# A new unit order, separate raw slots for gate and own units, and the gates' lower halves on VectorE

## The edit

- `BETWEEN` changes from (5, 5, 6, 2, ...) to (8, 0, 4, 4, 4, ...): own units between the gate units. The first gate unit moves from place 25 to place 20, and the last unit of the stage is now a gate unit.
- Gate units get two raw slots of their own, own units four; ScalarE issues the loads in the order in which slots come free.
- GpSimd makes the lower halves of the 12 pair units only; those of the 20 gate units are made by VectorE, one instruction of 128 x 1024 each, at the places that `lo_until` sets.
- The score steps (`STEP_AT`) have new places, head 7's one or two token tiles (`kt`) earlier; the ada work has a new `PLAN`: 98 units in the heads stage and 30 behind it.
- Head 3 uses `gates_1` too, `v_sq`, `bs` and `gates_1` move in memory, and ScalarE's tasks get new places.

```diff
--- before.py
+++ after.py
@@ -84,14 +84,14 @@
 
 
 
-BETWEEN = (5, 5, 6, 2, 2, 2, 2, 3, 3, 2, 3, 3, 2, 2, 2, 2, 2, 2, 2, 2, 2)
+BETWEEN = (8, 0, 4, 4, 4, 4, 4, 4, 3, 3, 2, 3, 3, 2, 3, 3, 2, 3, 3, 2)
 
 
 def stream_order():
 
     own = iter([("own", n, i) for n in range(len(OWN_GROUPS)) for i in range(8)])
     gates = iter([("gate", h, d, half) for h in range(2, HEADS) for d in ((0, 1) if h >= RASTER_HEADS else (1,)) for half in range(2)])
-    order = [("pair", i) for i in range(PAIR_UNITS)] + [next(own) for _ in range(8)]
+    order = [("pair", i) for i in range(PAIR_UNITS)]
     for between in BETWEEN:
         order += [next(own) for _ in range(between)]
         order += [gate for gate in (next(gates, None),) if gate]
@@ -124,24 +124,24 @@
 LAST_SPLIT = SPLIT[-1]
 
 
-STEP_AT = {}
-_b2, _b3 = ([gate_at(h, 1, half) for half in range(2)] for h in (2, 3))
-_f4, _b4, _f5 = [gate_at(4, 0, half) for half in range(2)], [gate_at(4, 1, half) for half in range(2)], gate_at(5, 0, 0)
-STEP_AT[0] = [(_b2[0], 5), (_b2[0], 7)] + [(_b2[0] + i, 0) for i in (1, 2, 3, 4, 5)] + [(_b2[1], 2)]
-STEP_AT[1] = [(_b2[1] + i, 0) for i in (3, 4, 5, 6)] + [(_b3[0], 1), (_b3[0], 3), (_b3[0], 5), (_b3[0], 7)]
-STEP_AT[2] = [(_b3[1], 7), (_f4[0], 1), (_f4[0], 3), (_f4[0], 5), (_f4[0], 7), (_f4[1], 1), (_f4[1], 3), (_f4[1], 5)]
-STEP_AT[3] = [(_b4[0], 4), (_b4[0], 6), (_b4[1], 0), (_b4[1], 2), (_b4[1], 4), (_b4[1], 6), (_f5, 0), (_f5, 2)]
-for _h in range(4, HEADS - 1):
-    _b = [gate_at(_h + 1, 1, half) for half in range(2)]
-    STEP_AT[_h] = [(_b[0], 0), (_b[0], 2), (_b[0], 4), (_b[0], 6), (_b[1], 0), (_b[1], 2), (_b[1], 4), (_b[1], 6)]
-STEP_AT[7] = [(U_VALUES + _kt // 2, _kt % 2) for _kt in (4, 5, 6, 7, 8, 9, 10, 12)]
+STEP_AT = {
+    0: [(21, 0), (21, 4), (21, 6), (22, 0), (24, 0), (26, 0), (26, 3), (26, 5)],
+    1: [(30, 0), (31, 4), (31, 6), (32, 0), (34, 0), (36, 1), (36, 3), (36, 5)],
+    2: [(40, 0), (41, 4), (41, 6), (42, 0), (44, 0), (46, 1), (46, 3), (46, 5)],
+    3: [(50, 0), (51, 4), (51, 6), (52, 0), (54, 0), (55, 1), (55, 4), (55, 6)],
+    4: [(61, 0), (62, 7), (65, 0), (66, 2), (66, 5), (67, 0), (70, 1), (70, 3)],
+    5: [(73, 3), (77, 0), (77, 3), (77, 6), (79, 0), (81, 2), (81, 5), (81, 7)],
+    6: [(87, 0), (88, 6), (90, 0), (92, 2), (92, 5), (93, 0), (95, 1), (95, 3)],
+    7: [(97, 0), (98, 0), (98, 1), (99, 0), (99, 1), (100, 0), (100, 1), (101, 0)],
+}
+assert all(u in GATE_OF or k == 0 or u >= U_VALUES for at in STEP_AT.values() for u, k in at)
 S_FAR = STEPS
 
 
 
 PLAN = (
-    (10, 0, 0, (0, 1, 1, 1, 1, 1, 1), 2), (0, 0, 1, (1, 1, 1, 1, 0, 1, 1), 2), (0, 0, 2, (1, 1, 2, 1, 2, 1, 1), 1), (1, 0, 2, (1, 1, 1, 2, 1, 2, 1), 0),
-    (0, 1, 4, (1, 1, 1, 1, 1, 1, 1), 0), (0, 1, 4, (1, 1, 1, 1, 1, 1, 1), 0), (0, 1, 4, (1, 1, 1, 1, 1, 1, 1), 1), (1, 1, 3, (2, 2, 2, 2, 2, 2, 2), 3))
+    (7, 0, 0, (1,) * 7, 1), (0, 0, 1, (1,) * 7, 1), (0, 0, 1, (1,) * 7, 1), (0, 0, 1, (1,) * 7, 1),
+    (2, 1, 3, (1,) * 7, 0), (1, 1, 3, (1,) * 7, 0), (1, 1, 3, (1,) * 7, 0), (1, 1, 3, (2,) * 7, 0))
 ADA_PLAN = []
 for _h in range(HEADS):
     _at = STEP_AT[_h]
@@ -163,14 +163,16 @@
     return min((u for u in GATE_OF if u > own_end(n)), default=None)
 
 
-def ring1_place(u):
-
-    return u if u < PAIR_UNITS else u - EARLY
+OWN_PLACE = {u: i for i, u in enumerate(u for u in OWN_OF if u >= PAIR_UNITS + EARLY)}
 
 
 def slot_of(u):
 
-    return (u - U_VALUES) % 3 + VALUES_SLOT if u >= U_VALUES else ring1_place(u) % RAW1
+    if u >= U_VALUES:
+        return (u - U_VALUES) % 3
+    if u < PAIR_UNITS:
+        return u % RAW1
+    return 2 + OWN_PLACE[u] % 4 if u in OWN_OF else SPLIT_INDEX[u] % 2
 
 
 def times_before(u):
@@ -182,15 +184,10 @@
     return max((v for v in range(u) if not PAIR_UNITS <= v < PAIR_UNITS + EARLY and slot_of(v) == slot_of(u)), default=None)
 
 
-VALUES_SLOT = 0
-
-
-def ring1_unit(place):
-    return place if place < PAIR_UNITS else place + EARLY
-
-
 
 U_SCALAR = PAIR_UNITS + EARLY + RAW1
+
+SCALAR_LOADS = sorted(range(U_SCALAR, U_OUT), key=user_before)
 
 RING_BEHIND = {4: 1, 7: 1, 10: 1, 13: 1, 16: 1}
 AT_LAST_HEAD = PLACES.index(("level", HEADS - 1, 0))
@@ -278,7 +275,7 @@
         tot = work("tot", 56.5, [P, 2, 128])
         score = work("score", 57.5, [P, 4, OWN])
 
-        gates_1 = work("gates_1", 59, [P, 2 * SEQ + CTX])
+        gates_1 = work("gates_1", 65, [P, 2 * SEQ + CTX])
         p_sb = work("p_sb", 71, [P, 2, 4 * OWN])
         u_tmp0 = work("u_tmp0", 73, [P, 4, OWN])
         u_tmp1 = own_sb[:, 0:4 * OWN].rearrange("p (h t) -> p h t", t=OWN)
@@ -290,8 +287,8 @@
         o_in = work("o_in", 20, [P, 2, 6 * 4 * OWN])
         vg = work("vg", 26, [P, UNIT])
         ws = work("ws", 30, [P, HEADS, OWN])
-        v_sq = work("v_sq", 65, [P, UNIT])
-        bs = work("bs", 69, [P, HEADS, OWN])
+        v_sq = work("v_sq", 36, [P, UNIT])
+        bs = work("bs", 71, [P, HEADS, OWN])
 
 
         def ring2_slot(what):
@@ -388,7 +385,7 @@
             return ring2[(u - U_RING2) % RAW2][:]
 
         def lo_of(u):
-            return lo1[:, ring1_place(u) % RAW1]
+            return lo1[:, slot_of(u)]
 
         def hi_of(u):
             return hi1[:, SPLIT_INDEX[u] % HI1]
@@ -500,7 +497,8 @@
                     load_unit(u)
             for m in range(ADA_SLOTS):
                 load_ada(m)
-            for u in range(PAIR_UNITS, U_SCALAR):
+
+            for u in [18, 19, 20] + list(range(PAIR_UNITS, 18)) + [21, 22, 23]:
                 load_unit(u)
             ahead = U_OUT
             for m in range(ADA_SLOTS, 2 * ADA_COLUMNS):
@@ -525,7 +523,7 @@
 
         @block.gpsimd
         def _(pool):
-            for u in SPLIT:
+            for u in range(PAIR_UNITS):
                 pool.wait_ge(hi_done, SPLIT_INDEX[u] + 1)
                 for half in (slice(0, HALF), slice(HALF, UNIT)):
                     pool.tensor_tensor(lo_of(u)[:, half], raw_of(u)[:, half], hi_of(u)[:, half].bitcast(F32), ALU.subtract).then_inc(lo_done, 1)
@@ -576,12 +574,12 @@
                         hi(u)
                 tokens_hi(kt)
 
-            next_load = U_SCALAR
+            next_load = 0
 
             def load_next():
 
                 nonlocal next_load
-                u = next_load
+                u = SCALAR_LOADS[next_load]
                 gate = gate_unit(u)
                 act.wait_ge(unit_used, user_before(u) + 1)
                 act.dma_start(raw_of(u), w_gates[gate] if gate is not None else w_stream[stream_unit(u)]).then_inc(landed(u)[0], 16)
@@ -589,7 +587,7 @@
 
             def loads_before(end):
 
-                while next_load < U_OUT and user_before(next_load) < end:
+                while next_load < len(SCALAR_LOADS) and user_before(SCALAR_LOADS[next_load]) < end:
                     load_next()
 
             def keep_own(n):
@@ -629,13 +627,14 @@
                     loads_before(gate_at(h, d, 1))
                 act.wait_ge(unit_used, (PAIR_UNITS - 1 if first_phase else gate_at(h, d, 1)) + 1)
                 if h == 1:
-                    act.wait_ge(unit_used, PAIR_UNITS + EARLY)
+                    act.wait_ge(unit_used, PAIR_UNITS + 3)
                 elif h:
-                    act.wait_ge(prep_done, 1 if h == 2 else h)
+
+                    act.wait_ge(prep_done, h - 1 if h <= RASTER_HEADS else h)
                 elif d == 0:
                     act.wait_ge(lb_ready, 1)
                 fwd, bwd, bwd_ctx = PAIR_BANKS[h] if first_phase else (B_F, B_B, B_CB[:, 0:CTX])
-                if h == 1:
+                if h in (1, 3):
                     pairs = [(gates_1[:, SEQ:2 * SEQ], bwd[:]), (gates_1[:, 2 * SEQ:], bwd_ctx)] if d else [(gates_1[:, 0:SEQ], fwd[:])]
                 elif d == 0 and not column(h):
                     pairs = [(gates[:, 1], fwd[:])]
@@ -728,39 +727,50 @@
                     after(u, keep_own, n)
                     after(u, own_result, n)
 
-            after(PAIR_UNITS, gate, 0, 0)
-            after(PAIR_UNITS, gate, 0, 1)
-            own_tasks(0, own_end(0) + 1)
-            after(own_end(0) + 1, gate, 1, 0)
-            after(own_end(0) + 1, gate, 1, 1)
-            own_tasks(1, gate_at(2, 1, 1))
-            after(gate_at(2, 1, 1), gate, 2, 0)
-            after(gate_at(2, 1, 1), keep_scores, 0)
-            after(gate_at(2, 1, 1) + 1, gate, 2, 1)
-            own_tasks(2, gate_at(3, 1, 0))
-            after(gate_at(3, 1, 1), keep_scores, 1)
-            after(gate_at(4, 0, 0), gate, 3, 0)
-            after(gate_at(4, 0, 0), gate, 3, 1)
-            after(gate_at(4, 0, 1), gmlp_root)
-            after(gate_at(4, 0, 1), keep_scores, 2)
-            for h in range(RASTER_HEADS, HEADS):
-                after(gate_at(h, 1, 1 if h == RASTER_HEADS else 0), gate, h, 0)
-                if h < HEADS - 1:
-                    after(gate_at(h + 1, 0, 0), gate, h, 1)
-                    after(gate_at(h + 1, 0, 0), keep_scores, h - 1)
-            for n in range(3, 7):
-                own_tasks(n, next_gate(n))
```

(70 more changed lines are left out.)

## The computation

```python
sh1, sc1, g1, sh2, sc2, g2 = adaln(c, w_ada[layer], b_ada[layer])      # silu(c) @ w_ada + b
h_lat = modulate(rms_norm(x, norm1_gain[layer]), sh1, sc1)
h_ctx = modulate(rms_norm(ctx, norm1_gain[layer]), csh1, csc1)
# token_mixer
lat = jnp.split(h_lat @ w_in, cuts, axis=-1)          # u, v, q, i, f_fwd, f_bwd, g
cx = jnp.split(h_ctx @ w_in, cuts, axis=-1)
a_lat = gmlp_group(lat[0], lat[1], w_s, b_s, v_gain)
b_lat, b_ctx = hgrn2_group(lat[2:], cx[2:], lb, o_gain, rows, with_ctx)
# hgrn2_group: gates of both directions over all tokens, heads 4 to 7 in column order
f = lbd + (1 - lbd) * jax.nn.sigmoid(z)
k = 1 - f
out = hgrn2_chunk_scan(q, k, v, log f)
# back in the layer
x = x + g1[:, None, :] * (mix_lat @ w_out[layer])
h = modulate(rms_norm(x, norm2_gain[layer]), sh2, sc2)
x = x + g2[:, None, :] * squared_relu_mlp(h, w_ff1[layer], w_ff2[layer])
```

## Baseline

| what | value |
|---|---|
| time, median of 3 runs | 1096.09 us (1094.23 to 1097.52) |
| profiled execution's own time | 1098.57 us |
| its span, slowest core (of 8: 1078.5 to 1096.8) | 1096.8 us |
| busy PE, DVE, ACT, POOL | 82%, 41%, 19%, 9% |
| DMA over the span | 293 GB/s, 321.81 MB |
| longest part of the chain that ended last | DMA ring<-in_w_stream 34% |

### Its profile

One profiled execution on the slowest core, in us unless ns is written; L12 is line 12 of the kernel. 1 busy time (PEld: TensorE's weight loads), 2 busy tenths in 40 slices (PEclk: granted clock), 3 DMA queues, 4 the chain that ended last, 5 costly groups with the idle time before them and its releaser, 6 DMA issues.

```text
span 1096.8 us, 12597 instructions; the slowest of 8 cores (1078.5 to 1096.8 us)
## 1 busy us (share of the span) xinstructions
PE 899.7 (82%) x5060; PEld 525.7 (48%) x5060; DVE 445.8 (41%) x900; ACT 205.0 (19%) x340; POOL 101.3 (9%) x68
## 2 busy tenths in 40 slices
PE   0399999779688989999999999887777776767676
PEld 0167765556466767778899872422212121212121
DVE  4635653867777777877774421300000000000001
ACT  5422332211311303130534210100000000000000
POOL 0213330211202212131000000000000000000000
PEclk9989998899898999999999998899999999999998
DMA  9999999888576786878488999999999999999996
GB/s 286 335 309 312 340 328 302 265 283 252 173 269 230 231 268 220 261 257 278 135 277 289 303 315 332 330 336 329 333 338 326 339 326 336 334 324 338 334 326 234
DMA packets 89098, 321.81 MB, mean 293 GB/s; under 512 B 11728, under 2 KB 11856, under 8 KB 88272
## 3 DMA queue, kind: packets, MB, share of 16 engines
q1 hardware_dynamic: 76368, 274.87, 76.3%
q10 hardware_dynamic: 12672, 46.14, 12.6%
HBM read 320.45 MB, written 0.52 MB: 293 GB/s over the span
## 4 chain that ended last, share of the span: by engine, by line
DMA 38%; PE 28%; DVE 8%; issue 2%; SPq 1%; ACT 0%; DVEq 0%
DMA ring<-in_w_stream 34%; PE bank L1293 5%; DMA ada_w<-in_w_adat 4%; PE bank L1395 3%; DVE ada_w L898 3%; PE bank L1396 2%; PE bank L1397 2%; PE bank L1440 2%; PE bank L1426 2%; PE bank L1441 2%; PE bank L1442 2%; PE bank L1317 2%; PE bank L1456 2%; SPq L485 1%; PE bank L1494 1%
## 5 line engine op out<-in xcount | busy, mean ns | idle before, releaser
L898 DVE SCALAR_TENSOR_TENSOR ada_w<-ada_w,c_row 128x1024 f32<-128x1024 f32 x128 | 166.8, 1315 | 85.4 <-DMA ada_w<-in_w_adat 85.1
L1293 PE MATMUL bank<-ring,hid 128*64 128x512 f32 x512 | 136.5, 622 | 52.7 <-DMA ring<-in_w_stream 52.5
L1293 PE MATMUL bank<-ring,xs 128*64 128x512 f32 x512 | 133.5, 624 | 37.7 <-DMA ring<-in_w_stream 34.3
L531 POOL TENSOR_TENSOR lo<-raw,hi 128x512 fp32r<-128x512 f32 x64 | 101.1, 1599 | 401.1 <-ACT hi L562 401.1
L1395 PE MATMUL bank<-hl,hi 128*128 128x512 f32 x320 | 118.4, 370 | 5.3 <-POOL lo L531 5.3
L1396 PE MATMUL bank<-hl,hi 128*128 128x512 f32 x320 | 112.0, 350 | 0.0
L1397 PE MATMUL bank<-hl,lo 128*128 128x512 f32 x320 | 111.8, 349 | 0.0
L1293 PEld LDWEIGHTS bank<-ring,hid 128*64 128x64 f32 x512 | 26.5, 136 | 156.9 <-DMA ring<-in_w_stream 154.2
L1293 PEld LDWEIGHTS bank<-ring,xs 128*64 128x64 f32 x512 | 29.1, 138 | 129.1 <-DMA ring<-in_w_stream 110.4
L1177 DVE TENSOR_TENSOR hid<-squares 128x256 f32<-128x256 f32 x16 | 6.8, 426 | 191.4 <-ACT squares L712 191.4
L1167 DVE SCALAR_TENSOR_TENSOR x<-bank,mod,x 128x64 f32<-128x64 f32 x16 | 3.4, 278 | 190.3 <-PE bank L1494 190.3
(11 more groups left out here) (180 smaller groups left out, 1154.6 us busy)
## 6 DMA issues: line engine op xcount, KB each, us to landing
ring<-in_w_stream SPq DMA_DIRECT2D x288, 512.0 KB, 18.9
ada_w<-in_w_adat SPq DMA_DIRECT2D x128, 512.0 KB, 6.3
raw<-in_w_stream ACTq DMA_DIRECT2D x68, 512.0 KB, 6.9
ada_w<-in_w_ada SPq DMA_DIRECT2D x64, 512.0 KB, 10.2
raw<-in_w_gates ACTq DMA_DIRECT2D x20, 512.0 KB, 7.0
x_all<-in_xt SPq DMA_DIRECT2D x4, 1536.0 KB, 16.7
raw<-in_w_gates SPq DMA_DIRECT2D x12, 512.0 KB, 13.6
early<-in_w_stream SPq DMA_DIRECT2D x6, 512.0 KB, 12.7
```

The lines of the kernel that those rows point to most:

```text
L531: pool.tensor_tensor(lo_of(u)[:, half], raw_of(u)[:, half], hi_of(u)[:, half].bitcast(F32), ALU.subtract).then_inc(lo_done, 1)
L898: dve.scalar_tensor_tensor(w, w, 1.0, c_row[:, half], ALU.mult, ALU.mult, accum_out=sums[:, n:n + 1]).then_inc(ada_summed, 1)
L1293: mm = pe.matmul(dst[half * OWN:(half + 1) * OWN, :], src[:, 2 * i + half, 0:OWN], raw_of(u)[:, half * HALF:(half + 1) * HALF], start=firs ...
```

## Expected

Bounds: VectorE's chain early in the heads stage, TensorE from 350 to 525 us, DMA from 562 us. 18 us gained less 9 less 2 was given as 7 to 9 us faster: 1088 us, range 1073 to 1102.

## On the chip

The kernel now needs 1.6% more time.

The changed kernel took 1113.49 us (median; 1108.93 to 1117.73) against 1096.47 us for the kernel before, a ratio of 1.0157 with a 95% interval of 1.0111 to 1.0203: 17.0 us slower.

A forecast was written before the change was run, and what follows sets the result against it.

The forecast's parts named there:

- The heads stage is bound by VectorE's chain first, by TensorE later: Heads stage: VectorE's chain bounds the first part, TensorE 350 to 525 us; of TensorE's 28.8 idle us about 18 return.
- the interleaving: Heads stage: four own units instead of five or six between early gates give each head an equal share of TensorE.
- VectorE's load stays the same: Heads stage: 20 lower halves add 24 us; 12 ada units remove 16 us, less GpSimd contention some 8 us more.
- 12 units behind the stage are 20 us of transfer: Behind the heads stage: 6.3 MB more at about 310 GB/s, partly hidden in idle DMA time; some 9 us given back.
- Head 7's earlier steps help: 525 to 562 us: head 7's earlier steps let about half of 17 us of idle DMA be used.
- The gate unit at the very end of the stage costs about 2 us: End of the heads stage: the last gate unit costs about 2 us more of waiting.
- The way to the other side: Heads stage: late lower halves cost TensorE about 1 us at each of 20 gate units; 1104 us, slower at 0.22.
- After 562 us the DMA engines are the bound: From 562 us on: DMA engines 93% busy; after the values stage, bytes still to be moved set the end.

## Looking back

### Why the prediction was wrong

Forecast were 1088 us, 8 us faster; measured were 1113.49 against 1096.47 us, 17.0 us slower. Times within an execution are means of four cores of the one that was profiled, unless they say otherwise.

**The main cause.** Of VectorE's 128 ada units (reductions of 512 KB tiles of adaLN weights) the change moves 12 from the heads stage to behind its last score work, where 30 instead of 18 now stand. In VectorE's program they come after an instruction that waits for ScalarE's copy of head 7's scores ("head 7's rest"), and SyncE issues 283 of the 288 loads of the output and MLP weights only behind the last ada load. With this move alone, the old kernel took 1110.21 us beside 1094.62 us unmoved (ratio 1.0137, against 1.0157 for the whole change). After the change VectorE idled 17.5 us ahead of them on core 3 (4.2 before) and the DMA engines were busy 58% instead of 93% from 562 to 590 us. From head 7's rest to the last ada unit it was 66.4 instead of 40.7 us, about 2.2 us for each unit, and on every core of the eight kernels that were run (before, after and six variants) the span ended 456 to 465 us after the last of them started. With 8 of the units put into the idle time, the new kernel took 1096.4 and 1098.0 us.

Step by step:

- *The heads stage is bound by VectorE's chain first, by TensorE later; an equal share of own units per head gives TensorE 18 idle us back.* The stage did end earlier, but by 8.4 us (10.6 us over all eight cores), and not through the order. TensorE's idle time from 225 to 525 us fell from 25.2 to 20.6 us on core 3. The old order with 98 instead of 110 ada units in the stage ended it 10.7 us earlier; the new order with 110 units ended it 5.9 us later than before. In the new order 12 ada units are worth 14.3 us of the stage, close to 12 times their 1.22 us on VectorE. That taking VectorE's units out shortens the stage in either order bears out that VectorE's chain was a limit; the prediction then credited the gain to the interleaving, which leaves the chain as long as it is, instead of to the units taken out. Its rows also lack the stage's first 50 us, since TensorE takes the first own unit at about 174 us and not at 225 us.
- *VectorE's load stays the same: 24 us of lower halves come, 16 us of ada units and 8 us of GpSimd's contention go.* The sizes were right: a lower half took 1220 ns, and ada units beside the heads' work fell from 1363 to 1216 ns once GpSimd was still; with nothing but its subtractions put back into the changed kernel they took 1312 ns on core 3. The Trainium skill, GPSIMD Engine Reference, section 8 (Key points), says that GpSimd shares its SBUF interfaces with VectorE, with contention where VectorE's instruction has two SBUF inputs; the ada unit has two, and the traces agree, with 147 ns per unit between the two kernels and 96 ns where only that was edited. Which engine makes the lower halves made no difference to the time that is clear of its spread: 1113.49 us with VectorE and 1112.43 us with GpSimd at 98 units ahead, 1101.76 and 1101.52 us at 110.
- *12 units behind the stage are 20 us of transfer; half of the 17 us of DMA time that lay idle from 525 to 562 us is used for them, and 9 us are given back.* This is the step that turned the sign. By its own numbers, 20 less 8.5, the term is 11.5 us and the forecast some 4 us faster instead of 8. It cost 25.7 us. A unit took 2.2 us instead of the 1.7 us that 310 GB/s give: 30 units in 66.4 us are an estimated 237 GB/s, of the 308 GB/s that were moved in all from 590 to 625 us, as the values stage loads its own weights meanwhile (seven of 512 KB on core 3). And nothing of it was hidden. Idle DMA time was counted as if any queued load could use it, but ada loads have three slots that only VectorE empties. From 525 to 562 us VectorE is in head 7's score steps with their fixed number of ada units; then it stood in the wait. So on core 3 the DMA engines were busy 0.51 of the first 37 us of the values stage, as before (0.50), and then 0.76 up to head 7's rest instead of 0.94. (From 525 to 562 us they are busier, 0.83 instead of 0.63, since the stage began 7.5 us earlier there.)
- *Head 7's earlier steps help.* They did not. ScalarE's copy stayed behind token tile 13, so from the start of the values stage to head 7's rest it was 72 to 73 us both before and after; the earlier steps only lengthened VectorE's wait. With the copy behind tile 11 it was 63 us, and the kernel took 1100.78 us. The line that places the copy is not in the diff, and the prediction did not look for what VectorE waits for behind the last step.
- *The gate unit at the very end of the stage costs about 2 us.* TensorE waited 2.3 us for the last gates on core 3, and 0.4 us before. Right.
- *The way to the other side: lower halves come late at each of 20 gate units, 1 us each, 1104 us.* The side was right, but by luck, as the way was not. TensorE waited for VectorE's lower half once, 10.9 us, at the first gate unit, as VectorE was in the 7 ada units ahead of head 0 and waited up to 16.5 us for a load. With GpSimd making the lower halves, TensorE stood as long (10.3 us) at head 0's first score step.
- *After 562 us the DMA engines are the bound, and the end is set by bytes still to be moved.* Behind the last ada load this holds. Before it, the order of issue set the pace: from 565 to 583 us nothing could be issued on SyncE's queue on core 3, and from then on (0.95 busy from 590 to 625 us) the engines had to move the ada units before the ring.

The sum with measured terms: 8.4 us gained in the heads stage, 25.7 us lost between head 7's rest and the last ada unit, 17.3 us slower. Over all eight cores it is 10.6 and 26.1 us, 15.5 us slower, so the exact agreement with the measured 17.0 us is in part luck.

**What stays open.** At 110 ada units ahead of the merge the new order is still 5 to 7 us slower than the old (ratios 1.0065 and 1.0049), with the values stage 6 to 8 us later (4 to 7 us over all eight cores). The early stand of 10 to 13 us in TensorE is likely most of it: over all eight cores TensorE was busy 43.8 of the 50 us from 175 to 225 us before the change, and 37.6 and 38.9 us in these two kernels (39.1 us in the changed one), 5 to 6 us less. That is argued from the traces and no run removed the stand: the order, its slots and its score steps were not tried apart. Nor do the parts add up: 1.37% for the 12 units alone and 0.65% for the rest of the change alone make 2.0%, and the whole is 1.57%.

The Trainium skill, Perfetto Trace Analysis, section Optimization Strategy, advises for kernels with several regimes to find the gaps on the engine that limits the regime and what they wait for. Here that leads to the result: the engine that should be saturated at 562 us is the DMA, its gap is SyncE's from 565.1 to 583.5 us, and it goes back through the slots that VectorE empties to ScalarE's copy.

### What to carry to other kernels

When a change moves work from one stage to a later one, find the instruction behind which it stands in its own engine's program and in the queue that loads for it. Idle DMA time is worth something only to loads whose slots are free at that time. Fillers of an in-order engine belong in front of its known waits: with 8 units moved across one 17.5 us wait, some 16 of 17 lost us came back in the two executions there are. And when steps are made earlier, the consumer's place must move with them, or the time turns into a wait.

### What the runs showed of the hardware

VectorE's ada unit, 128x1024 f32 with two SBUF operands, ran at 1363 ns on average with GpSimd's subtractions beside it and at 1216 ns without, 12% more; with that as the only difference, on one core, it was 1312 and 1216 ns, 8% more. GpSimd's own half of 128x512 took 1654 ns beside it, more than VectorE's whole of 128x1024. Neither had an effect on the time of this kernel that is clear of its spread.
